# A two-layer decoder trunk on one core: a buffer of its own for odd gate chains, an earlier scan, and one matmul unit moved between two state updates

**Trace summary.** One profiled execution on the slowest core, in us unless ns is written; L12 is line 12 of the kernel. 1 busy time (PEld: TensorE's weight loads), 2 busy tenths in 40 slices (PEclk: granted clock), 3 DMA queues, 4 the chain that ended last, 5 costly groups with the idle time before them and its releaser, 6 DMA issues.

```text
span 3944.3 us, 48797 instructions
## 1 busy us (share of the span) xinstructions
PE 3871.2 (98%) x18074; PEld 3132.9 (79%) x18074; DVE 2774.9 (70%) x4573; ACT 1516.9 (38%) x2246; POOL 1318.1 (33%) x760
## 2 busy tenths in 40 slices
PE   6999999999999999999999999999999999999999
PEld 5777778888888888888877678788888888887887
DVE  5626558988777758888765363489787776588886
ACT  3536533343333333333344373433433333433332
POOL 2432333440000017777334223334300000386772
PEclk9999999999999999999999999999999999999999
DMA  7544342666776579999745342237677764899995
GB/s 278 194 159 155 113 139 98 220 234 246 275 262 220 201 258 395 363 358 357 266 162 208 133 134 81 85 111 245 230 258 263 257 241 179 311 368 355 353 353 200
DMA packets 411804, 918.96 MB, mean 233 GB/s; under 512 B 38352, under 2 KB 176464, under 8 KB 409968
## 3 DMA queue, kind: packets, MB, share of 16 engines
q1 hardware_dynamic: 327600, 664.77, 48.6%
q0 software_dynamic: 45056, 134.38, 9.2%
q10 hardware_dynamic: 38976, 117.66, 7.7%
HBM read 794.00 MB, written 256.90 MB: 266 GB/s over the span
## 4 chain that ended last, share of the span: by engine, by line
PE 83%; issue 7%; POOL 4%; DVE 3%; DMA 2%; ACT 1%; SPq 0%; POOLq 0%; ACTq 0%; DVEq 0%
PE ps L1011 14%; PE ps L1012 14%; PE ps L1013 14%; PE ps L1029 10%; PE ps L1031 10%; PE ps L1030 10%; POOL w_lo L961 4%; PE ps L1352 2%; PE ps L1253 1%; PE ps L1257 1%; PE ps L1255 1%; DMA raw<-in_stream_dram 1%; PE ps L1220 1%; PE ps L1234 1%; PE ps L1210 1%
## 5 line engine op out<-in xcount | busy, mean ns | idle before, releaser
L569 ACT ACTIVATE w_hi<-raw 128x1024 fp32r<-128x1024 f32 x504 | 533.5, 1059 | 1599.1 <-PE ps L1013 1330.5
L1011 PE MATMUL ps<-h_hi,w_hi 128*128 128x512 f32 x2784 | 1092.3, 392 | 1.6 <-ACT gel L877 0.6
L1012 PE MATMUL ps<-h_hi,w_lo 128*128 128x512 f32 x2784 | 1085.8, 390 | 0.0
L1013 PE MATMUL ps<-h_lo,w_hi 128*128 128x512 f32 x2784 | 1085.1, 390 | 0.0
L961 POOL TENSOR_TENSOR w_lo<-raw,w_hi 128x1024 fp32r<-128x1024 f32 x244 | 619.0, 2537 | 1118.3 <-ACT w_hi L569 1118.3
L966 POOL DMA_INDIRECT acts<-expert_act,e_act x256 | 366.6, 1432 | 1246.0 <-DMA expert_act<-gel 1168.6
L1011 PEld LDWEIGHTS ps<-h_hi,w_hi 128*128 128x128 f32 x2784 | 522.0, 187 | 119.0 <-issue 9.7
L1013 PEld LDWEIGHTS ps<-h_lo,w_hi 128*128 128x128 f32 x2784 | 521.2, 187 | 112.7
L1012 PEld LDWEIGHTS ps<-h_hi,w_lo 128*128 128x128 f32 x2784 | 521.5, 187 | 101.4
L1755 DVE TENSOR_TENSOR w_lo<-raw,w_hi 128x1024 fp32r<-128x1024 f32 x192 | 234.9, 1224 | 276.4 <-ACT w_hi L569 276.4
L974 POOL DMA_INDIRECT down<-expert_down,e_row x256 | 332.4, 1298 | 224.1 <-DVE y L1892 96.8
(11 more groups left out here) (271 smaller groups left out, 6072.2 us busy)
## 6 DMA issues: line engine op xcount, KB each, us to landing
raw<-in_stream_dram SPq DMA_DIRECT2D x648, 512.0 KB, 3.5
expert_down<-in_stream_dram SPq DMA_DIRECT2D x256, 512.0 KB, 5.2
expert_act<-gel ACTq DMA_DIRECT2D x256, 256.0 KB, 2.1
raw_more<-in_stream_dram SPq DMA_DIRECT2D x128, 512.0 KB
expert_gate<-gatebuf ACTq DMA_DIRECT2D x12, 4096.0 KB, 12.9
a_in<-expert_act SPq DMA_DIRECT2D x128, 384.0 KB
g_in<-expert_gate SPq DMA_DIRECT2D x128, 384.0 KB
ada_first<-in_stream_dram SPq DMA_DIRECT2D x3, 2048.0 KB, 20.4
```

Source lines behind the costliest of these rows:

```text
L569: return act.activation(o, i, ACT.Copy)
L1011: pe.matmul(o, w_hi[:, s, w], mov_hi[:, c, :], start=c == 0, stop=False)
L1012: pe.matmul(o, w_lo[:, s, w], mov_hi[:, c, :], start=False, stop=False)
L1013: mm = pe.matmul(o, w_hi[:, s, w], mov_lo[:, c, :], start=False, stop=c == KC - 1)
```

**Timings so far.**

| | before |
|---|---|
| median of 3 runs | 3938.44 us (3938.33 to 3940.66) |
| profiled execution, its own time | 3946.07 us |
| span of the profile | 3944.3 us |
| granted TensorE clock, mean share | 0.996 |
| TensorE matmuls busy | 3871.2 us (98%) |
| VectorE busy | 2774.9 us (70%) |
| ScalarE busy | 1516.9 us (38%) |
| GpSimd busy | 1318.1 us (33%) |
| TensorE's share of the chain that ended last | 83% |

**Reference program.**

```python
def gla_branch(q, k, v, gate_lr, r, w2, b2, norm_g):
    # S_t = diag(alpha_t) S_{t-1} + k_t^T v_t ; o_t = q_t S_t ; alpha_t = sigmoid(x W1 W2 + b)^(1/tau)
    log_a = jax.nn.log_sigmoid((gate_lr @ w2 + b2)) / GLA_TAU        # 4 heads of 128 channels, 512 tokens
    ...
    def step(S, inp):                                                # 8 chunks of 64 tokens
        qn, kn, vn, gn = inp
        b = jnp.cumsum(gn, axis=1)
        b_last = b[:, -1]
        q_dec = qn * jnp.exp(b)
        k_inv = kn * jnp.exp(-b)
        attn = jnp.where(causal, jnp.einsum('bthd,bshd->bhts', q_dec, k_inv), 0.0)
        o = jnp.einsum('bhts,bshv->bthv', attn, vn) + jnp.einsum('bthd,bhdv->bthv', q_dec, S)
        k_tail = kn * jnp.exp(b_last[:, None] - b)
        S = S * jnp.exp(b_last)[..., None] + jnp.einsum('bshd,bshv->bhdv', k_tail, vn)
        return S, o

for l in range(2):
    h = rms_norm(x, norm1_g[l]) * (1.0 + sc1) + sh1                  # sc, sh, g: silu(c) @ w_ada[l] + b_ada[l]
    gq, gk, gv, glr, gr, sq, sk, sv, ga, gb = jnp.split(h @ w_in[l], splits, axis=-1)
    ya = gla_branch(gq, gk, gv, glr, gr, ...) @ w_up_a[l]
    yb = swa_branch(sq, sk, sv, ...) @ w_up_b[l]
    x = x + g1 * ((sigmoid(ga) * ya + sigmoid(gb) * yb) @ w_out[l])
    x = x + g2 * peer_ffn(rms_norm(x, norm2_g[l]) * (1.0 + sc2) + sh2, ...)
```

**Modification.** Three edits. Abs, Exp and Ln of heads 1 and 3 write a 2 KB buffer `soft_odd` instead of `tmp[:, 0]`, and ScalarE's wait for the decay of the head before is gone. VectorE does each `decay_of` and each `decayed` one row unit earlier in its order, that is ahead of the `w_ada` units that go with the next unit. In the first block of 128 tokens unit `U_SQ + 1` is moved to between the two halves of the state update; it stood behind both.

```diff
+    soft_odd = at("soft_odd", Z + 98, [P, SEQ])
...
+        def soft_of(h):
+
+            return soft_odd[:] if h % 2 else tmp[:, 0, :]
...
                     act.wait_ge(gate_mm, k + 1)
-                    if h:
-                        act.wait_ge(decay, k)
-                    step(act.activation(tmp[:, 0, :], ps[:, 2 + h % 2, :], ACT.Abs, bias=gb))
-                    step(act.activation(tmp[:, 0, :], tmp[:, 0, :], ACT.Exp, scale=-1.0))
-                    act.activation(tmp[:, 0, :], tmp[:, 0, :], ACT.Ln, bias=1.0).then_inc(soft, 1)
+                    step(act.activation(soft_of(h), ps[:, 2 + h % 2, :], ACT.Abs, bias=gb))
+                    step(act.activation(soft_of(h), soft_of(h), ACT.Exp, scale=-1.0))
+                    act.activation(soft_of(h), soft_of(h), ACT.Ln, bias=1.0).then_inc(soft, 1)
...
                     updates(l, p, 0)
-                    if p:
-                        unit(l, U_SQ + 3 * p)
+                    between = U_SQ + 3 * p if p else U_SQ + 1
+                    unit(l, between)
                     updates(l, p, 1)
-                    for m in range(U_SQ + 3 * p + 1, min(U_SQ + 3 * p + 3, U_MIXA)):
+                    for m in range(between + 1, min(U_SQ + 3 * p + 3, U_MIXA)):
                         unit(l, m)
...
-                step(tt_op(tmp[:, 2, :], tmp[:, 1, :], tmp[:, 0, :], ALU.subtract))
+                step(tt_op(tmp[:, 2, :], tmp[:, 1, :], soft_of(h), ALU.subtract))
...
                     for n in range(*streamed_at(m)):
                         streamed_modulation(l, N_ADA1 + n, silu_first)
-                    n = m - (U_V + 4)
+                    n = m - (U_V + 3)
                     if 0 <= n < 2 * GH:
                         (decayed if n % 2 else decay_of)(l, n // 2)
```

**Effect.** The kernel needs nearly the same time, 0.47% less.

| | before | after |
|---|---|---|
| median | 3938.44 us (3938.20 to 3940.66, 5 runs) | 3921.53 us (3920.48 to 3922.88, 5 runs) |
| ratio to before | | 0.9953, 95% interval 0.9942 to 0.9963 |
| span of the profile | 3944.3 us | 3921.1 us |
| mean granted TensorE clock | 0.996 | 0.998 |
| matmuls busy | 3871.2 us (98%) | 3863.6 us (99%) |

The change made the kernel 16.9 us faster by the medians. The spans of the two profiles differ by more, 23.2 us, because the profiled execution of before took 3946.07 us, 7.6 us above its median; about 5 of these lie near 3550 us, in a part that the change does not touch, where TensorE had three short waits and then 3.4 us at half clock.

A forecast was written before the change was run, and what follows sets the result against it. TensorE was taken to bound the kernel. Waits for v and split weights (11.4 us) plus the state update (3.0) made 14.4 us; less 1.4 for later weight slots, 13 us saved: 3925.4 us, range 3921 to 3933.

The forecast's parts named there:

- All the waits for v and for split weights go, worth 11.4 us: TensorE's waits for late v moves and split weights, 12.4 us, nearly all go, less 1 us at the first head.
- The waits count for their own length alone: In the touched stretch, the gain was reckoned from TensorE's waits, 15.9 us in both layers, with no term for its clock.
- 1.4 us off for weight slots that VectorE frees later: In the weight ring, VectorE would free slots later after the change; 1.4 us was deducted from the 14.4 us gain.
- The unit between the halves of the first state update, 3.0 us: At the first state update, the moved unit removes 3.5 us of waits, less 0.5 us for changes between matmul kinds.
- The buffer of its own for odd heads brings little: On ScalarE, the separate buffer alone gains little, since the next Abs is reached after the decay anyway; no size given.
- Up to 6 us off ScalarE's stop before the three Exp of each head: Before each head's three Exp, ScalarE's 5.66 us stop for VectorE's scan shrinks by up to 6 us per head.
- The way to the other side: VectorE frees modulation slots some 4 us later, so ScalarE waits for data: 2 us lost per head, 3951 us; slower 0.04.

The follow-up runs named there:

- long hold: The changed kernel with four added copies of 128x512 on ScalarE ahead of the move of the second v group, in each layer: 3929.51 us.

**Why the prediction had the direction and the main path right, and the gain too small.**

The prediction was 3925.4 us, 13 us saved, with a range of 3921 to 3933 us; the kernel took 3921.5 us, 16.9 us less than the 3938.4 us of before. The ratio of 0.9953 (0.9942 to 0.9963) puts it at 3919.9 us, just under the range.

**The main cause.** VectorE does the gate decays of the four heads one unit sooner, ahead of a modulation unit (a unit of `w_ada`) on whose data it had waited 3.2 us and worked 2.9 us. With this edit alone the kernel took 3925.4 us beside 3940.6 us for the kernel before on that chip, 15.2 us less; by the starts of the same matmuls it gives 14.8 us of the 17.8 us that the whole change gives in the two layers. Of these 17.8 us 11.5 come from waits in the row units, 3.3 from half clock that no longer follows the longest of them, and 3.1 from the moved unit. ScalarE, which works in order, gets to the splits and to the moves of v out of PSUM earlier; TensorE's waits for these in the row units fell from 11.9 us to 1.4 us with all three edits. The edit moves the products that follow the decay too, and no run tells which of the two moves did it.

**All the waits for v and for split weights go, worth 11.4 us.** Right. Comparing the starts of the same matmuls, these waits gave back 5.8 us in layer 0 and 5.7 us in layer 1, 11.5 us. The way there was not quite as reckoned: of the 4.9 us of waits for split weights 0.5 us lies near 550 us, outside the touched stretch, and the waits inside it fell by 10.5 us. A wait that goes gives back a little more than it lasted, because it is counted from the end of a matmul of 0.39 us, and without it the next one would have started 0.23 us after the start of that one.

**The waits count for their own length alone.** This is the step that failed: the sum put what follows a wait at nothing and had no term for TensorE's clock. In the kernel before, TensorE stood still for 3.1 us once per layer, for the move of the second v group out of PSUM, and 0.4 to 1.2 us after it had resumed the granted clock was 0.50 (1.2 in place of 2.4 GHz) for 3.4 us, in which the same matmuls took 1.6 us longer. With the wait down to 0.7 us no such stretch follows, so 3.3 us more were saved than the waits themselves. Put back by added work on ScalarE, a wait of 2.0 us brought no half clock and cost 1.3 us per layer; a wait of 3.3 us brought it in both layers and cost 2.7 us plus 1.6 and 2.8 us. (Of each loss 0.4 us came back within the row units.) The stretches could have been read from the windows of the trace before. The Trainium skill, "TensorE: Matmul & The Clock Gate", under "Terms", puts the loss at about the throttled time times the share of pulses withheld; for 3.4 us at half clock that is an estimate of 1.7 us, and the trace agrees with 1.6 us. For the stretches of 6.8 us it gives an estimate of 3.4 us, where 2.7 to 2.9 us were lost; 0.6 to 1.2 us of each stretch fell on the wait itself.

**1.4 us off for weight slots that VectorE frees later.** A second miss, and without a source in the rows: nothing of it was seen. VectorE's own waits for the data of modulation units fell, from 29.8 us to 18.1 us between 100 and 220 us, and in the touched stretches no wait of ScalarE for a load showed up. Without this deduction and with the clock the sum is 11.5 + 3.3 + 3.1 = 17.9 us, against 17.8 us by the matmul starts and 16.9 us by the medians.

**The unit between the halves of the first state update, 3.0 us.** Right. The two waits of 1.8 us went, and the matmul starts show 1.55 us gained in each layer in the full change, 3.1 us, so that about 0.2 us per layer came back, 0.5 us together as allowed for; the moved unit alone gained 1.45 us in each by its trace. A unit of 5.4 us stands between the halves now, against a wait of 1.8 us.

**The buffer of its own for odd heads brings little.** Right: it brings nothing that can be seen. The kernel with the earlier scan alone keeps within 0.3 us of the changed kernel through all row units. By its order, ScalarE waits for the decay of head h - 1 in the Exp that precede the Abs of head h, so the removed wait had never held it up.

**Up to 6 us off ScalarE's stop before the three Exp of each head.** Too high: the stop fell by 1.7 to 2.4 us. The decay of head 1 began 4.7 us sooner by the two profiles, 5.8 us counted from the same matmul, but one VectorE instruction in it was stretched by 2.1 us. So the stop ended 2.6 us sooner; it also began 0.2 us sooner, which makes it 2.4 us shorter. GpSimd was forming a w_lo just then; this is its row in the changed kernel:

```profile
129.17 2.65 POOL L964 TENSOR_TENSOR w_lo<-raw,w_hi 128x1024 fp32r<-128x1024 f32 x1 [3.96 <-ACT w_hi L574]
```

The scan, which takes 1.22 us by itself, started at 129.59 us and took 3.31 us: it ended 1.1 us after GpSimd did. Before, the modulation unit that stood there paid this (2.89 us in place of 1.22 us). The Trainium skill, "SBUF — State Buffer", section "SBUF: two separate sides", calls the port pair of the two engines an exclusive lock, for which a VectorE instruction with two SBUF inputs waits until a GpSimd instruction that reads SBUF and started first is over; this case's trace agrees to 0.1 us, with the end of the scan 1.1 us behind GpSimd's, where the scan takes 1.2 us. The miss did no harm to the sum, since the 2.6 to 6.5 us by which ScalarE came earlier were enough.

**The way to the other side,** in which VectorE holds back the ring of weights, ScalarE waits for data and the time is 3951 us, did not happen. One run shows a beginning of it: with the scan sooner alone, ScalarE waited 4.7 us for a load once, at 2126.9 us, where in the changed kernel it waits 4.4 us for TensorE, and no matmul came later for it.

**What to carry to other kernels.**

When a wait of the engine that bounds the kernel is to be removed, look in the trace at the granted clock in the few us behind it: if it falls to half there, the wait costs that too. Of several edits that go together, ask for each which recorded wait it removes; a wait that an earlier instruction of the same in-order engine already implies is worth nothing. And in an in-order queue put work that others wait for ahead of work that waits for data itself, but expect an instruction that moves next to GpSimd's work to take over the delay that its predecessor had there.

**What the runs showed of the hardware.**

- The half clock does not coincide with the standstill. The stretches of 3.4 us began 0.4 to 1.2 us after TensorE had resumed (before: resumed at 157.59 us, half clock from 158.8 us; resumed at 2104.04 us, half clock from 2104.4 us), so they fall on busy time and show in no list of waits. Those of 6.8 us began 0.6 to 1.2 us before it resumed (unit moved alone: half clock from 157.59 us, resumed at 158.75 us).
- Waits of 0.7 and 2.0 us of TensorE were followed by full clock, waits of 3.1 and 3.3 us by half clock, each in both layers. Over the kernel before, the one with the unit moved alone and the one with the long hold, three stretches behind these waits were 3.4 us long and cost 1.6 us each, and three were 6.8 us long and cost 2.7 to 2.9 us.
- The length of a single wait does not settle it. In the kernel before, waits of 0.3, 0.9 and 1.2 us within 5 us near 3550 us (TensorE busy for 3.57 of 6.00 us) were followed by 3.4 us at half clock, and so was a wait of 2.8 us that ended at 48.7 us (busy for 0.66 of the 3.30 us from 46.2 us on). Single waits of 1.8 us, with TensorE busy on both sides, were followed by full clock, four of four.
- In the changed kernel one instruction in each of the eight decays took 2.0 or 2.1 us longer than its other executions, whichever stood beside GpSimd's subtraction: the scan (3.31 against 1.22 us), the subtraction (2.72 against 0.69 us) or the difference (2.71 against 0.69 us). In the kernel before four of the eight had such an instruction (the subtraction, 2.08 to 2.16 us), and no GpSimd subtraction ran beside the other four.
